# First layer's memory attention by blocks of queries, between the tiles of the output projection

## The chip, the cores and the metric

One Trainium2 chip, all 8 NeuronCores. Each core runs the same program on its own two of the 16 sequences; nothing is exchanged between cores. The metric is the device time in microseconds of the slowest core, lower is better. TensorE (PE) multiplies matrices into PSUM banks; ScalarE (ACT), VectorE (DVE) and GpSimd (POOL) work on what it leaves; POOL and SyncE (SP) also issue the DMAs.

## What is computed

Two layers; the first mixes tokens by retention, the second by forgetting attention, and both have four heads of cross-attention to 256 memory tokens. The heads' outputs are joined and go through one output projection, with a norm before and after, and an MLP follows.

```python
for i in range(DEPTH):                                   # DEPTH = 2
    h = rmsnorm(x, g_pre_mix[i])
    # layer 0: q, k, v, gate, mq = split(h @ w_in_ret); self_out = retention(...) (768 columns)
    # layer 1: forgetting attention (768 columns)
    mem_out = memory_attention(mq, mem, g_mem[i], w_mem_kv[i])        # 4 heads x 64 = 256 columns
    mixed = concatenate([self_out, mem_out], axis=-1)
    x = x + rmsnorm(mixed @ w_out[i], g_post_mix[i])
    h = rmsnorm(x, g_pre_mlp[i])
    u = relu(h @ w_up[i])
    x = x + rmsnorm((u * u) @ w_down[i], g_post_mlp[i])

def memory_attention(mq, mem, g_mem, w_mem_kv):          # per head:
    s = einsum('bshd,bmhd->bhsm', mq, mk) * 64 ** -0.5   # 256 keys
    return einsum('bhsm,bmhd->bshd', softmax(s), mv)
```

## The kernel before

Everything is kept transposed: features on the 128 partitions, tokens along the free dimension, in four blocks of 512 tokens per sequence. A plan (`make_plan`) writes one list of items in order; five programs, one per engine, walk the same list and each does its part of every item. So the order of the list is the order of work on every engine, and an engine that waits holds up all that it has behind. `P.take(ring, key, *emptied)` gives a buffer or PSUM bank out of a ring in turn, and the next one who takes it waits for the `emptied` events. `P.weight` gives a weight slot and lets POOL load the next weight into it once the last matmul that reads it is done.

In layer 0 the list has, after retention, three stages:

- `mem_attn`: first eight query projections (two pairs of heads `u`, four blocks `b`; eight 128x512 matmuls each, L925, and a copy by ACT, L1326). Then 32 steps, in the order `u`, head of the pair `hh`, query block `qb`, half of the keys `kt`: a score matmul (L985), ACT's exponential out of PSUM (L1265), and two steps later a value matmul (L992). The value weights hold 64 columns of ones, so that the other 64 rows of the same bank are the softmax's sums. After a head's second value matmul ACT takes Ln (L1255) and Exp with scale -1 (L1258) of the sums, into the single buffer `rl`, and DVE multiplies (L1598) into `mixT`, rows 6 and 7. Scores use four banks, the value accumulators two (banks 4 and 5), the probabilities four buffers.
- `out_proj`: for each block `b` of tokens eight tiles `oc`. A tile is eight matmuls (L925), a copy to `hT` by DVE (L1668), a square by ACT (L1407), and a matmul with ones that adds the square to the block's sums (L943), which PE does two tiles later. Matmuls 6 and 7 of a tile read the memory heads of that block. After every tile up to two items of a list `behind` follow: the rstd of a finished block (Ln and Exp on ACT, L1413 and L1416), then eight tails (DVE multiplies, L1484, POOL adds to x, L1707, through three buffers), then the MLP's norm of blocks 0 and 1: squares on ACT (L1233), sums on PE (L952), Ln and Exp (L1225, L1227), products on DVE (L1472). Items of block 0 begin at the fourth tile of block 1, those of block 1 at the sixth tile of block 2. The block's sums use banks 4 and 5 in turn, and a bank is freed by the last tail of the block that used it.
- `mlp`: up projection (L1148) and down projection (L1158).

In layer 1 memory heads are already mixed into the forgetting attention (`fox`); that code is not touched. `u2hi` is one large SBUF tile used by turns: the output weights lie in its first half, `mqT` (the memory queries) at columns 8192 to 12287, and the squares of the norm (`G0` to `G7`) there too, once the queries are done with.

## Time and profile before

| | |
|---|---|
| median of 3 runs | 3803.12 us (3797.73, 3803.12, 3890.99) |
| profiled execution | 3794.41 us |
| its span on the slowest core (core 2) | 3792.9 us |
| spans of the 8 cores | 3777.5 to 3792.9 us |
| granted TensorE clock, mean of the span | 0.960 to 0.964 |
| HBM | 368.17 MB read, 19.92 MB written, 102 GB/s over the span |

The views that are used below: the page (busy time of every engine over the span); the stretches (busy time of each engine between two instants, the number of instructions, and the mean granted clock, where 1.00 is 2.4 GHz and 0.5 is 1.2 GHz); the timeline (start, duration, engine, line, operation, what is written and read, how many in a row, and, in brackets, how long the engine sat idle before and who released it). A busy PE isn't a PE at its peak: matmuls overlap, and a row's 0.38 us is longer than the distance to the next matmul.

### The profile page before, as it was taken

How to read it: one execution, taken by the hardware profiler on the slowest of the kernel's cores; microseconds unless marked ns; L12 is line 12 of the kernel's file. 1: busy time of each engine (PE TensorE's matmuls, PEld its weight loads, DVE VectorE, ACT ScalarE, POOL GpSimd, SP SyncE). 2: the span in 40 equal slices, each digit the busy share in tenths (PEclk: the TensorE clock that was granted, in tenths of full speed). 3: DMA queues.
4: the chain of work that ended last, by engine and by line, in shares of the span. 5: the costliest groups of instructions: out<-in, count | busy, mean ns of one | idle time of the engine just before them, and what ended most of it. 6: DMA issues, size and time to landing. Idle time of an engine off the chain costs nothing.

```text
span 3792.9 us, 60111 instructions; the slowest of 8 cores (3777.5 to 3792.9 us)
## 1 busy us (share of the span) xinstructions
PE 3457.6 (91%) x19120; PEld 1662.4 (44%) x19120; DVE 1480.9 (39%) x2481; ACT 1749.6 (46%) x3212; POOL 820.3 (22%) x1077
## 2 busy tenths in 40 slices
PE   2888999999899999999949989999999998999996
PEld 1454344444444534444425534444444454444442
DVE  4664442342633335223236635324244332442412
ACT  2666532231688863222226774313237888432210
POOL 1354221212100012112125622212130000221211
PEclk9898899999999999999969979999999999999998
DMA  7344045555100104566464421555531002054654
GB/s 191 64 85 79 4 70 73 76 93 80 16 11 13 24 12 59 73 110 123 71 160 82 90 53 17 76 72 76 73 59 16 13 13 32 6 76 72 120 76 89
DMA packets 138797, 246.22 MB, mean 65 GB/s; under 512 B 19520, under 2 KB 21696, under 8 KB 138496
## 3 DMA queue, kind: packets, MB, share of 16 engines
q0 software_dynamic: 94176, 171.48, 31.7%
q1 hardware_dynamic: 44320, 70.89, 6.6%
q8 instruction: 168, 2.75, 0.3%
q14 instruction: 133, 1.09, 0.1%
HBM read 368.17 MB, written 19.92 MB: 102 GB/s over the span
## 4 chain that ended last, share of the span: by engine, by line
PE 78%; DVE 5%; ACT 5%; issue 5%; DMA 4%; POOL 1%; SPq 1%; DVEq 0%; ACTq 0%; POOLq 0%
PE pb L1148 23%; PE pb L1158 23%; PE pb L925 9%; PE pb L1135 5%; PE pb L1093 4%; PE pb L1110 4%; PE pb L1083 2%; DMA mixT_s<-scrF 2%; PE pb L1008 2%; ACT scrB L1296 1%; PE pb L952 1%; DMA wr_s<-wall 1%; DVE hT_s L1472 1%; ACT rl_s L1255 1%; DVE scrF L1484 1%
## 5 line engine op out<-in xcount | busy, mean ns | idle before, releaser
L1148 PE MATMUL pb<-hT_s,wr_s 128*128 128x512 bf16 x4096 | 895.6, 381 | 5.9 <-DMA wr_s<-wall 5.6
L1693 POOL DMA_DIRECT2D wr_s<-wall x570 | 305.8, 536 | 1991.6 <-PE pb L1158 758.7
L1148 PEld LDWEIGHTS pb<-hT_s,wr_s 128*128 128x128 bf16 x4096 | 402.3, 98 | 496.6 <-issue 20.3
L1420 ACT ACTIVATE scrB<-pb 128x512 bf16<-128x512 f32 x512 | 304.5, 597 | 574.0 <-PE pb L1148 552.2
L1296 ACT ACTIVATE scrB<-pb 128x512 bf16<-128x512 f32 (+3 forms) x1024 | 485.7, 546 | 119.0 <-PE pb L1113 46.6
L1158 PE MATMUL pb<-mixT_s,wr_s 128*128 128x512 bf16 x2048 | 461.6, 379 | 0.5 <-DMA wr_s<-wall 0.5
L1158 PE MATMUL pb<-u2hi_s,wr_s 128*128 128x512 bf16 x2048 | 454.9, 379 | 1.2 <-DMA wr_s<-wall 1.2
L1426 ACT ACTIVATE scrB<-pb 128x512 bf16<-128x512 f32 x128 | 76.4, 597 | 777.8 <-DVE hT_s L1678 777.8
L1135 PE MATMUL pb<-scrB,u2hi_s 128*128 128x512 bf16 x960 | 335.3, 352 | 53.4 <-ACT scrB L1296 40.6
L1678 DVE CAST hT_s<-pb 128x512 bf16<-128x512 f32 x128 | 82.5, 686 | 727.7 <-PE pb L1158 727.7
L1158 PEld LDWEIGHTS pb<-u2hi_s,wr_s 128*128 128x128 bf16 x2048 | 200.3, 98 | 243.1 <-issue 1.7
L1158 PEld LDWEIGHTS pb<-mixT_s,wr_s 128*128 128x128 bf16 x2048 | 200.3, 98 | 242.4 <-issue 1.4
L925 PE MATMUL pb<-mixT_s,u2hi_s 128*128 128x512 bf16 x1024 | 246.6, 386 | 0.0
L925 PE MATMUL pb<-hT_s,wr_s 128*128 128x512 bf16 x832 | 212.0, 401 | 22.0 <-ACT scrF L1337 10.8
L1673 DVE TENSOR_TENSOR u2hi_s<-scrB 128x512 bf16<-128x512 bf16 x256 | 118.3, 465 | 276.1 <-ACT scrB L1420 276.0
L1110 PE MATMUL pb<-rsd,u2hi_s 68*128 68x512 bf16 (+3 forms) x640 | 219.6, 351 | 5.1 <-DVE small_s L1630 4.9
L1673 DVE TENSOR_TENSOR mixT_s<-scrB 128x512 bf16<-128x512 bf16 x256 | 143.9, 562 | 198.8 <-ACT scrB L1420 198.2
L1707 POOL TENSOR_TENSOR xT_s<-xT_s,scrF 128x512 f32<-128x512 f32 x112 | 139.2, 1264 | 361.6 <-DVE scrF L1484 361.6
L1663 DVE TENSOR_TENSOR mixT_s<-pb,rl_s 64x512 bf16<-64x512 f32 x128 | 88.1, 689 | 314.2 <-ACT rl_s L1258 314.0
L1472 DVE SCALAR_TENSOR_TENSOR hT_s<-xT_s,cst_s,rsd 128x512 bf16<-128x512 f32 x224 | 152.9, 746 | 90.8 <-ACT rsd L1227 90.8
L1484 DVE SCALAR_TENSOR_TENSOR scrF<-hT_s,cst_s,pb 128x512 f32<-128x512 bf16 x224 | 164.5, 742 | 47.1 <-DMA outT<-scrF 29.9
L1135 PEld LDWEIGHTS pb<-scrB,u2hi_s 128*128 128x128 bf16 x960 | 94.1, 98 | 185.1 <-issue 134.5
(189 smaller groups left out, 4128.1 us busy)
## 6 DMA issues: line engine op xcount, KB each, us to landing
wr_s<-wall POOLq DMA_DIRECT2D x570, 256.0 KB, 3.9
mixT_s<-scrF SPq DMA_DIRECT2D x192, 128.0 KB, 2.4
outT<-scrF SPq DMA_DIRECT2D x64, 256.0 KB, 3.1
u2hi_s<-wall POOLq DMA_DIRECT2D x62, 256.0 KB, 5.8
xT_s<-xT SPq DMA_DIRECT2D x4, 2048.0 KB, 23.2
xT_s<-xT SPq DMA_DIRECT2D x32, 256.0 KB, 5.8
mixT_s<-wall POOLq DMA_DIRECT2D x22, 256.0 KB, 8.6
u2hi_s<-rtab SPq DMA_DIRECT2D x32, 128.0 KB, 3.6
```

What stands on the lines that cost most here:

```text
L925: ins = pe.matmul(pb[:], lhsT=wu[:, k, :], rhs=src(k), start=k == 0, stop=k == NCH - 1)
L1093: ins = pe.matmul(bank[:], lhsT=wu[:, k, :], rhs=hT[:, k, bsl(b)], start=k == 0, stop=k == 7)
L1110: ins = pe.matmul(sc[:, 0:wd], lhsT=at("kx", s, p)[0:68, hh, tsl(kt)], rhs=qx(("qx", s, p, qb))[0:68, hh, BLK - wd:BLK], start=True, stop= ...
L1135: pe.matmul(ob[:, BLK - wd:BLK], lhsT=v, rhs=at("fp", s, i - AHEAD)[:, 0:wd], start=kt == 0, stop=fox_last(tile)).then_inc(*M.at("fpv", (s ...
L1148: ins = pe.matmul(pb[:], lhsT=wu[:, k, :], rhs=hT[:, k, bsl(b)], start=k == 0, stop=k == 7)
L1158: ins = pe.matmul(acc[b][:], lhsT=wu[:, k, :], rhs=u2T(f, b), start=f == 0, stop=f == 31)
L1296: act.activation(out=pt[:, 0:wd], in_=at("fs", s, i)[:, 0:wd], func=AF.Exp, scale=0.125).then_inc(*M.at("fex", (s, i)))
L1420: act.activation(out=r[:], in_=at("up", *k)[:], func=AF.Relu).then_inc(*M.at("relu", tuple(k)))
L1472: dve.scalar_tensor_tensor(out=hT[:, c, bsl(db)], in0=xT[:, c, bsl(b)], scalar=gcol(gi, l, c), in1=at("nrs", s, l, gi, b)[:], op0=ALU.mult ...
L1484: dve.scalar_tensor_tensor(out=t[:], in0=y, scalar=gcol(gi, l, oc), in1=rs, op0=ALU.mult, op1=ALU.mult).then_inc(*M.at("tst", (s, l, gi, b ...
L1673: dve.tensor_tensor(out=u2T(f, b), in0=r[:], in1=r[:], op=ALU.mult).then_inc(*M.at("u2", tuple(k)))
L1693: pool.dma_start(out=buf[slot], in_=wall_d[wall_idx[unit]]).then_inc(*M.at(f"w_{slot}", n, 16))
```

## The change

The steps of memory attention in layer 0 are ordered by query block instead of by head, and a head is split into two items: scores (two score matmuls, two exponentials) and values (two value matmuls, Ln, Exp, product). The four heads of query block 0 stand between the query projections (`mem_first`). The heads of block b + 1 stand between the tiles of the output projection's block b, for b = 0 to 2: scores ahead of even tiles, values ahead of odd ones. The fourth block of the output projection has none. To make room in PSUM, the value accumulator is bank 6 alone, and the norm's sums of blocks 0 and 1 in layer 0 use bank 7 alone; the query projections use banks 0 to 3 instead of 0 and 1. As `mqT` is now live longer, the squares `G0` to `G7` move to columns 12288 and up. The number of matmuls, ACT, DVE and POOL operations and DMAs is the same.

```diff
-PB = ("bank0", "bank1")
+MO = ("bank6",)
+NB = ("bank7",)
-def mem_steps():
-    return [(u, hh, qb, kt) for u in range(2) for hh in range(2) for qb in range(NBLK) for kt in range(2)]
+def mem_heads(qb):
+    return [(u, hh, qb) for u in range(2) for hh in range(2)]
@@ norm_sq
-            P.take(SM, ("nss", s, l, gi, b), ("nrs", (s, l, gi, b, "ln")))
+            P.take(NB if l == 0 and gi == 2 and b < 2 else SM, ("nss", s, l, gi, b), ("nrs", (s, l, gi, b, "ln")))
@@ make_plan
-    def mem_attn(s, l):
-        for u in range(2):
-            for b in range(NBLK):
-                P.take(PB, ("mq", s, l, u, b), ("mqc", (s, l, u, b)))
-                P.add("mq", s, l, u, b)
-            P.weight(W3, ("mq", l, u), s, ("mq", (s, l, u, 3)))
-        n = len(mem_steps())
-        for i in range(n + 2):
-            if i < n:
-                u, hh, qb, kt = mem_steps()[i]
-                if kt == 0:
-                    P.take(OB, ("mo", s, l, u, hh, qb), ("mix", (s, l, 6 + u, hh, qb)))
-                    P.take(RL, ("rl", s, l, 6 + u, hh, qb), ("mix", (s, l, 6 + u, hh, qb)))
-                P.take(P4, ("ms", s, l, i), ("mex", (s, l, i)))
-                P.take(BS, ("mp", s, l, i), ("mpv", (s, l, i)))
-            P.add("ma", s, l, i)
+    def mem_query(s, u, b):
+        P.take(P4, ("mq", s, 0, u, b), ("mqc", (s, 0, u, b)))
+        P.add("mq", s, 0, u, b)
+        if b == 3:
+            P.weight(W3, ("mq", 0, u), s, ("mq", (s, 0, u, 3)))
+
+    def mem_scores(s, *head):
+        for kt in range(2):
+            P.take(P4, ("ms", s, *head, kt), ("mex", (s, *head, kt)))
+            P.take(BS, ("mp", s, *head, kt), ("mpv", (s, *head)))
+        P.add("ms", s, *head)
+
+    def mem_values(s, u, hh, qb):
+        P.take(MO, ("mo", s, u, hh, qb), ("mix", (s, 0, 6 + u, hh, qb)))
+        P.take(RL, ("rl", s, 0, 6 + u, hh, qb), ("mix", (s, 0, 6 + u, hh, qb)))
+        P.add("mv2", s, u, hh, qb)
+
+    def mem_first(s):
+        mem_query(s, 0, 0)
+        mem_query(s, 1, 0)
+        rest = [(u, b) for b in range(1, NBLK) for u in range(2)]
+        for head in mem_heads(0):
+            mem_scores(s, *head)
+            for _ in range(2):
+                if rest:
+                    mem_query(s, *rest.pop(0))
+                    if len(rest) % 2:
+                        mem_values(s, *head)
+            if not len(rest) and head[:2] == (1, 1):
+                mem_values(s, *head)
@@ out_proj
             for oc in range(8):
+                if l == 0 and b + 1 < NBLK:
+                    (mem_values if oc % 2 else mem_scores)(s, *mem_heads(b + 1)[oc // 2])
                 P.take(P4, ("op", s, l, oc, b), ("osq", (s, l, oc, b)))
@@ make_plan, layer 0
-                mem_attn(s, l)
+                mem_first(s)
@@ build_once
-            buf[f"G{i}"] = u2hi[:, 8192 + i * BLK:8192 + (i + 1) * BLK]
+            buf[f"G{i}"] = u2hi[:, 12288 + i * BLK:12288 + (i + 1) * BLK]
@@ pe_program
+            def ms(s, u, hh, qb):
+                p0 = 64 * hh
+                w.wait_ge("mkc", (s, 0, u))
+                w.wait_ge("mqc", (s, 0, u, qb))
+                for kt in range(2):
+                    sc = spot("ms", s, u, hh, qb, kt)
+                    pe.matmul(sc[:], lhsT=mkT[p0:p0 + 64, 0, u, tsl(kt)], rhs=mqT[p0:p0 + 64, u, bsl(qb)],
+                              start=True, stop=True).then_inc(*M.at("ms", (s, u, hh, qb, kt)))
+
+            def mv2(s, u, hh, qb):
+                ob = spot("mo", s, u, hh, qb)
+                w.wait_ge("mvd", (s, 0, 1, 1))
+                for kt in range(2):
+                    w.wait_ge("mex", (s, u, hh, qb, kt))
+                    ins = pe.matmul(ob[:], lhsT=mvaug[:, 0, kt, u, 64 * hh:64 * hh + 128], rhs=at("mp", s, u, hh, qb, kt)[:],
+                                    start=kt == 0, stop=kt == 1)
+                ins.then_inc(*M.at("mpv", (s, u, hh, qb)))
@@ act_program: at "ms" the two exponentials, at "mv2" Ln and Exp of the sums; dve_program: at "mv2" the product
...
```

## Rows read from the trace of the kernel before

**Rows 1.** The page, busy time of each engine over the span.
```profile
PE 3457.6 (91%) x19120; PEld 1662.4 (44%) x19120; DVE 1480.9 (39%) x2481; ACT 1749.6 (46%) x3212; POOL 820.3 (22%) x1077
```

**Rows 2.** Stretches of layer 0: queries, attention, blocks 2 and 3; attention of sequence 1.
```profile
core 2: us, PE busy (x) PEld busy (x) DVE busy (x) ACT busy (x) POOL busy (x), PEclk, DMA share, GB/s
345.20:361.70 16.50, 16.50 (x66) 6.89 (x65) 0.69 (x1) 5.50 (x9) 5.93 (x10) 0.84 0.67 91
361.70:399.70 38.00, 32.11 (x65) 6.57 (x65) 9.63 (x14) 35.53 (x63) 0.53 (x1) 0.58 0.18 31
...
431.20:449.90 18.70, 17.70 (x82) 7.70 (x80) 12.05 (x19) 10.15 (x19) 6.12 (x5) 1.00 0.00 1
449.90:475.60 25.70, 19.85 (x83) 8.13 (x82) 15.87 (x25) 12.46 (x23) 9.83 (x8) 0.93 0.01 2
...
2229.50:2267.80 38.30, 32.48 (x65) 6.63 (x65) 9.63 (x14) 35.79 (x63) 0.53 (x1) 0.57 0.11 17
```

**Rows 3.** Timeline of memory attention, sequence 0: PE, ACT and DVE.
```profile
start us, us, engine line op out<-in xcount [idle before <-releaser]
...
372.52 0.60 PE L985 MATMUL pb<-u2hi_s,mkT_s 64*128 64x512 bf16 x1
...
373.06 0.61 PE L992 MATMUL pb<-scrB,mvaug_s 128*128 128x512 bf16 x1
...
390.56 1.09 ACT L1265 ACTIVATE scrB<-pb 128x512 bf16<-128x512 f32 x2
...
391.67 0.59 ACT L1255 ACTIVATE rl_s<-pb 64x512 f32<-64x512 f32 x1
...
392.35 0.63 ACT L1258 ACTIVATE rl_s<-rl_s 64x512 f32<-64x512 f32 x1
...
393.01 1.08 ACT L1265 ACTIVATE scrB<-pb 128x512 bf16<-128x512 f32 x2
393.09 0.68 DVE L1598 TENSOR_TENSOR mixT_s<-pb,rl_s 64x512 bf16<-64x512 f32 x1 [1.76 <-ACT rl_s L1258]
```

**Rows 4.** Timeline of the output projection's block 0: product, copy, sum, square.
```profile
402.60 0.69 DVE L1598 TENSOR_TENSOR mixT_s<-pb,rl_s 64x512 bf16<-64x512 f32 x1 [1.50 <-ACT rl_s L1258]
403.33 0.69 DVE L1668 CAST hT_s<-pb 128x512 bf16<-128x512 f32 x1
...
405.83 0.38 PE L943 MATMUL pb<-scrB,cbf_s 128*128 128x512 bf16 x1
...
407.78 0.38 PE L943 MATMUL pb<-scrB,cbf_s 128*128 128x512 bf16 x1
...
408.05 0.69 DVE L1668 CAST hT_s<-pb 128x512 bf16<-128x512 f32 x1 [1.25 <-PE pb L925]
408.83 0.60 ACT L1407 ACTIVATE scrB<-pb 128x512 bf16<-128x512 f32 x1 [1.35 <-DVE hT_s L1668]
```

**Rows 5.** Timeline of block 2: squares, the norm's products, a block's rstd.
```profile
435.49 0.59 ACT L1407 ACTIVATE scrB<-pb 128x512 bf16<-128x512 f32 x1
...
435.96 2.18 ACT L1233 ACTIVATE u2hi_s<-xT_s 128x512 bf16<-128x512 f32 x4
...
445.53 2.73 DVE L1472 SCALAR_TENSOR_TENSOR hT_s<-xT_s,cst_s,rsd 128x512 bf16<-128x512 f32 x4
...
449.45 0.66 ACT L1413 ACTIVATE pb<-pb,cst_s 128x512 f32<-128x512 f32 x1
...
450.20 0.58 ACT L1416 ACTIVATE pb<-pb 128x512 f32<-128x512 f32 x1
```

**Rows 6.** Timeline of PE in block 3, sequences 0 and 1.
```profile
459.17 0.38 PE L943 MATMUL pb<-scrB,cbf_s 128*128 128x512 bf16 x1 [3.34 <-DVE scrF L1484]
459.38 3.36 PE L925 MATMUL pb<-mixT_s,u2hi_s 128*128 128x512 bf16 x8
...
2319.47 1.89 PE L925 MATMUL pb<-mixT_s,u2hi_s 128*128 128x512 bf16 x8
...
2328.72 0.38 PE L943 MATMUL pb<-scrB,cbf_s 128*128 128x512 bf16 x1 [3.33 <-DVE scrF L1484]
```

More of the change, by code:

```diff
@@ L1179, in pe_program @@
                     project(("mq", s, l, u, b), ("mq", l, u), s, lambda c: hT[:, c, bsl(b)], "mq", norm_ready(s, l, b))
-                elif kind == "ma":
-                    ma(*k)
+                elif kind == "ms":
+                    ms(*k)
+                elif kind == "mv2":
+                    mv2(*k)
                 elif kind == "proj":
@@ L1327, in act_program @@
                         *M.at("mqc", (s, l, u, b)))
-                elif kind == "ma":
-                    ma(*k)
+                elif kind == "ms":
+                    for kt in range(2):
+                        pt = spot("mp", *k, kt)
+                        w.wait_ge("ms", (*k, kt))
+                        act.activation(out=pt[:], in_=at("ms", *k, kt)[:], func=AF.Exp, scale=0.125).then_inc(
+                            *M.at("mex", (*k, kt)))
+                elif kind == "mv2":
+                    s, u, hh, qb = k
+                    w.wait_ge("mpv", (s, u, hh, qb))
+                    attn_end(("mo", s, u, hh, qb), at("mo", s, u, hh, qb), s, 0, 6 + u, hh, qb)
                 elif kind == "rsin":
@@ L1590, in dve_program @@
                         *M.at("mvd", (s, l, u, kt)))
-                elif kind == "ma":
-                    s, l, i = k
-                    if i >= 2:
-                        u, hh, qb, kt = MSTEPS[i - 2]
-                        if kt == 1:
-                            p0 = 64 * hh
-                            w.wait_ge("rl", (s, l, 6 + u, hh, qb, "exp"))
-                            dve.tensor_tensor(out=mixT[p0:p0 + 64, 6 + u, bsl(qb)], in0=at("mo", s, l, u, hh, qb)[p0:p0 + 64, :],
-                                              in1=rl[p0:p0 + 64, :], op=ALU.mult).then_inc(*M.at("mix", (s, l, 6 + u, hh, qb)))
+                elif kind == "mv2":
+                    s, u, hh, qb = k
+                    p0 = 64 * hh
+                    w.wait_ge("rl", (s, 0, 6 + u, hh, qb, "exp"))
+                    dve.tensor_tensor(out=mixT[p0:p0 + 64, 6 + u, bsl(qb)], in0=at("mo", s, u, hh, qb)[p0:p0 + 64, :],
+                                      in1=rl[p0:p0 + 64, :], op=ALU.mult).then_inc(*M.at("mix", (s, 0, 6 + u, hh, qb)))
                 elif kind == "rot":
```

28 lines of the change are left out of this document (removed).

## The prediction, made before the change was built

> **What bounds the kernel now.** I read the page first: TensorE (PE) is busy 91% of the span, ScalarE (ACT) 46%, and the profiled execution took 3794.41 us [rows 1]. So only stretches in which PE isn't fed are worth anything. Next, the busy time by stretch over the part of layer 0 that the diff touches, which runs once per sequence [rows 2]. In the 16.5 us of the query projections PE works without a gap. In the 38.0 us of memory attention that follow, ACT is busy 35.5 us and the granted clock is 0.58, so most of that stretch runs at the 1.2 GHz level: 64 score and value matmuls are stretched over a stage that ACT sets. The second sequence repeats it (38.3 us, ACT 35.8, clock 0.57). In the output projection behind it the clock is back at 1.00 and ACT is busy about half of the time (10.15 of 18.7 us). The stage to shorten is therefore bound by ACT, the next one by PE, with ACT half idle; the change lays the one over the other. Last I read the timeline of both, for the order within a head and within a tile [rows 3, 4], for the normalization work between the tiles [rows 5], and for PE's waits in block 3 [rows 6].
>
> A head takes 2.45 us of ACT in steady state (390.56 to 393.01): two exponentials in 1.09 us, Ln, and Exp 0.68 us behind it; the product on VectorE (DVE) starts 0.74 us after that Exp begins and 0.11 after it ends, which is what a hop from one engine to the next costs [rows 3]. A tile of the output projection takes 1.95 us (sum matmul at 405.83, the next at 407.78), nine matmuls, so 0.216 us each; DVE's copy is followed 0.78 us later by ACT's square [rows 4].
>
> **What the change removes.** 12 of the 16 heads leave the ACT-bound stage. The four heads of query block 0 stay ahead of the output projection, put between query projections, which PE bounds: per head 16 query matmuls and 4 of the head, 20 x 0.216 = 4.3 us of PE, against 2.45 us of ACT for the head and two copies of 0.6, together 3.7 us. So of this part PE pays only for 12 added matmuls until the last head's scores, 2.6 us, beyond the 16.5 us of before [rows 2]: the last scores start at 361.7 + 2.6 = 364.3. The last head isn't covered. Its exponentials queue behind the last query copy, and then come values, Ln and Exp; the next head's exponentials can start only 3.8 us later (0.75 + 1.09 + 0.1 + 0.6 + 0.1 + 0.68 + 0.5), at 368.1.
>
> **What it adds to blocks 0 to 2.** Each pair of tiles now holds one head. PE's own work is 22 x 0.216 = 4.75 us per pair, from 18 x 0.216 = 3.9. But ACT and DVE take their work in the order written, and this makes a ring. Count from the start of a head's exponentials. They end at 1.09; values start a hop later at 1.19, the second of the two matmuls starts at 1.41 and ends at 1.79; Ln at 1.89; Exp at 2.57; DVE's product at 3.31; the copy of the odd tile stands behind it and starts 0.73 us later, at 4.04 (402.60 to 403.33) [rows 4]; its square 0.78 later at 4.82; and the next head's exponentials stand behind that square, 0.47 us later (435.49 to 435.96) [rows 5]: 5.29 us. The other branch, the even tile: PE goes from the values over the odd tile, a sum, the next scores and the even tile, 19 matmuls after the second value, so that the last of them starts at 5.51 and ends at 5.89; copy at 6.0, square at 6.78, and Ln may start 0.47 later, at 7.25. With a pair of c us that is 7.25 - c into the next pair, and it is 3.4 us from Ln to the next exponentials, so c = 7.25 - c + 3.4, which gives 5.3 too. I take 5.3 us a pair: PE waits some 0.5 us of it for the exponentials, ACT is busy about 3.6 us of it.
>
> A score or value matmul may cost PE more than 0.216. At the low clock score and value followed each other 0.54 us apart (372.52 to 373.06) [rows 3], where a tile's matmuls are 0.43 apart (eight in 3.36) [rows 6]: 0.11 more. Four of them per pair would add 0.44 us to the even branch and 0.2 to c. In the changed kernel two scores or two values stand together among a tile's matmuls, which follow each other without a gap [rows 4], so I stay at 5.3 and keep 5.5 for the range; below 4.75 nothing can go.
>
> Block 0: four pairs, 21.2, and 1.1 for the first, whose tile needs the last head's product of block 0: 22.3 us. Block 1: ACT's two operations for the rstd of block 0's sums, 0.75 apart [rows 5], stand ahead of a head's exponentials, 1.15; the tails on DVE delay later copies, 0.3; two squares at the end, 2 x 0.53 (four in 2.18) [rows 5], 1.0: 23.7 us. Block 2: six squares in its first pair, 2.75; the rstd of the norm, 1.15; eight products of the norm on DVE (four in 2.73) [rows 5], 1.7, and the rstd of block 1, 1.1; together 27.9 us.
>
> So the exponentials after block 2 would stand at 368.1 + 73.9 = 442.0, and PE, which runs 1.8 us ahead of them, enters block 3 at 440.2. Before it did so at 449.9 [rows 2]: 9.7 us gained. In the second sequence: 2229.5 + 2.6 + 3.8 + 73.9 - 1.8 = 2308.0, from 2319.5 [rows 2, 6]: 11.5 us.
>
> Block 3 has the same tiles and items as before. Its first sum waited 3.3 us in either sequence, [rows 6], for the last of block 1's eight tails to leave the bank that it wants, and the matmuls behind it ran slow once (eight in 3.36 us). Four of those tails are now spread over tiles of 2.65 us instead of 1.95, so that GpSimd's additions keep up and the last tail comes earlier against PE; I expect about 1.2 us of the wait to stay. That is 2 us twice and 1.5 us once, 5.5 us.
>
> **What is free.** The buffers of the squares move to another part of u2hi_s, which nothing reads at that time; the norm's sums now use one bank for two blocks, 20 us apart; the accumulator of values is one bank instead of two, and is emptied 2.9 us after it is written, while the next head writes 5.3 us later. The same number of DMAs is issued, on the same queues. The first up-weights now load while the output projection runs, as before. The query projections use four banks instead of two; they were not waiting for banks.
>
> **The sum.** 9.7 + 11.5 + 5.5 = 26.7 us, taken as 27: 3794.4 - 27 = 3767.4 in terms of the profiled execution. The lowest of the runs shown is 3.3 us above that execution and the median 8.7 us; I add 5 us and forecast 3772. Its own range, with pairs of 5.1 to 5.5 us and the 5.5 us of block 3 in doubt, is 3762 to 3784.
>
> **The clock, weighed.** In block 2 of before PE is short of work for a microsecond now and then, and the clock stays at 1.00; in block 3, with the 3.3 us wait, it is 0.93 [rows 2, 6]. In the changed blocks no wait is longer than about 1.5 us, so the sum uses the 2.4 GHz level throughout. The Trainium skill speaks against this in "TensorE: Matmul & The Clock Gate", section "A second HAM failure mode: psum-queue depth-cycling": a kernel whose TensorE idled briefly between groups of matmuls, as it cycled through PSUM banks, oscillated between the two clock levels and lost throughput. By that rule the interleaved blocks would be slow ones, which is the last rival below.
>
> **The rivals.**
> PE sets the pair (4.75 us), if DVE and ACT overlap better than the ring says, and the norm's items are hidden: three blocks are then 12 x 4.75 + 1.1 + 8 x 0.216 = 59.8 us instead of 73.9, 14.1 less, twice: 3744. For it speaks that ACT has 1.7 us of slack in a pair; against it that each hop of the ring is read from a row. Chance 0.13.
> The ring is longer, 6.0 us: some hops are worse when DVE, ACT and GpSimd are all in use, or the tails' waits for GpSimd get into it. 24 pairs x 0.7 = 17 us: 3789. For it: 3.3 us waits of just that kind exist [rows 6]. From 6.4 us a pair on, nothing is left of the gain. Chance 0.22.
> The gain is given back: the MLP behind has another limit, or block 3 waits longer. 3797. Against it: PE is the engine that the rest waits for, 91% busy [rows 1], and the stretch ends with PE's work. Chance 0.06.
> The other side: the clock drops in blocks 0 to 2. At the low level's pace of above, 0.43 and 0.54 us a matmul, a pair is 18 x 0.43 + 4 x 0.54 = 9.9 us, 4.6 more, 24 times: 110 us, so 3882. It decides from about six of the 24 pairs on (27 / 4.6). The gaps of half a microsecond per pair speak for it, the 1.00 in block 2, where PE also waits, against it. Chance 0.04.
> The forecast keeps 0.55.
>
> **The numbers.** The range 3752 to 3797 leaves out most of the first rival (0.09), the clock (0.04) and about 0.05 of the others. A measurement of this kernel tells about 2% from no change, 76 us here. Removing both attention stages at no cost at all would give just that, so faster by over 2% has 0.01; the clock rival ends on the line, so slower has 0.03; within 2% 0.96.
>
> **What would show it.** Score and value matmuls of about 0.38 us instead of 0.60 [rows 3], and a clock near 1.00 from the second half of the queries on. PE idle before the value matmuls, about 0.5 us each time, put down to ACT's exponentials. Blocks of some 22, 24 and 28 us. The first up matmul of sequence 0 near 462, from 475.6. In block 3 a wait of the first sum near 1 us. Pairs at 4.75 us without idle PE would show the first rival, pairs beyond 6 with ACT waiting for DVE the second, matmuls above 600 ns in the blocks the last.

## The result, and the profile after

The changed kernel is a little faster. Its median is 3776.05 us (six runs), that of the kernel before, over six runs of the same call, 3833.98 us; on comparable runs the ratio of after to before is 0.9926 with a 95% interval of 0.9897 to 0.9955, so 0.74% less time, give or take 0.29%. (The medians are further apart than the ratio, because some runs of either kernel had one half of the chip at a lower clock; the ratio leaves those out, and so does everything below.) The profiled execution of after took 3772.98 us, its slowest core 3771.4 us.

The slowest core is a noisy witness for 20 us: which core it is changes from kernel to kernel. Two quieter numbers are used from here on. The mean span of the 8 cores in the profiled execution fell from 3787.0 to 3759.9 us, by 27.1 us. And the **stage**, from ACT's first query copy to the first matmul of the MLP's up projection, is read on each core in both sequences, 16 times per kernel; its median fell from 126.8 to 114.2 us, which is 12.6 us per sequence and 25.2 us of the 27.1.

The page of after, the busy time of each engine over the span, beside [rows 1]: ACT, DVE and POOL did the same work; PE is busy 33 us less with the same number of matmuls, mostly because its score and value matmuls no longer run at the low clock.

```profile
PE 3424.1 (91%) x19120; PEld 1652.8 (44%) x19120; DVE 1478.2 (39%) x2481; ACT 1747.6 (46%) x3212; POOL 820.4 (22%) x1077
```

Stretches of after on its slowest core, columns as in [rows 2]: queries with the four heads of block 0; then blocks 0, 1 and 2, each from the exponentials of one head to those of the head four pairs later (the last ends where PE enters block 3); then block 3 up to the first up matmul.

```profile
core 1: us, PE busy (x) PEld busy (x) DVE busy (x) ACT busy (x) POOL busy (x), PEclk, DMA share, GB/s
341.70:364.20 22.50, 21.60 (x88) 8.18 (x87) 2.75 (x4) 14.90 (x27) 6.45 (x11) 0.93 0.72 113
364.20:386.70 22.50, 20.72 (x89) 7.61 (x87) 8.80 (x13) 13.46 (x25) 0.00 (x0) 1.00 0.03 5
386.70:411.10 24.40, 21.84 (x92) 8.10 (x90) 13.98 (x21) 15.98 (x29) 9.45 (x8) 1.00 0.00 0
411.10:437.00 25.90, 20.08 (x85) 7.87 (x86) 12.82 (x21) 18.30 (x34) 2.65 (x3) 1.00 0.00 1
437.00:458.80 21.80, 18.05 (x83) 7.84 (x82) 14.19 (x22) 11.11 (x20) 7.73 (x7) 1.00 0.05 14
```

The stretch of 38.0 us with a clock of 0.58 in [rows 2] is gone. On this core and in this sequence its work lies in blocks with a clock of 1.00, in which no engine is busy all the time: PE 92%, 90% and 78%, ACT 60%, 65% and 71%.

One pair of tiles on the timeline of after (start, duration, engine, line, what is written and read, idle time before and releaser; L1341 exponentials, L1010 values, L1276 and L1279 Ln and Exp, L1612 the product, L1682 the copy, L1424 the square):

```profile
370.14 0.60 ACT L1424 ACTIVATE scrB<-pb 128x512 bf16<-128x512 f32 x1 [1.83 <-DVE hT_s L1682]
370.64 1.08 ACT L1341 ACTIVATE scrB<-pb 128x512 bf16<-128x512 f32 x2
...
371.37 0.87 PE L1010 MATMUL pb<-scrB,mvaug_s 128*128 128x512 bf16 x2 [1.15 <-ACT scrB L1341]
...
372.39 0.59 ACT L1276 ACTIVATE rl_s<-pb 64x512 f32<-64x512 f32 x1 [0.18 <-PE pb L1010]
373.07 0.63 ACT L1279 ACTIVATE rl_s<-rl_s 64x512 f32<-64x512 f32 x1
...
373.80 0.69 DVE L1612 TENSOR_TENSOR mixT_s<-pb,rl_s 64x512 bf16<-64x512 f32 x1 [2.99 <-ACT rl_s L1279]
...
374.53 0.69 DVE L1682 CAST hT_s<-pb 128x512 bf16<-128x512 f32 x1
...
375.31 0.60 ACT L1424 ACTIVATE scrB<-pb 128x512 bf16<-128x512 f32 x1 [1.61 <-DVE hT_s L1682]
375.81 1.08 ACT L1341 ACTIVATE scrB<-pb 128x512 bf16<-128x512 f32 x2
```

This is the ring of the prediction, hop by hop. Counted from the exponentials at 370.64: Ln at 1.75, Exp at 2.43, product at 3.16, copy at 3.89, square at 4.67, next exponentials at 5.17 us. In this pair Ln waits for the values. In the later pairs of blocks 0 and 1 it starts right behind the even tile's square instead, 1.9 to 2.3 us after the exponentials, which is the prediction's other branch:

```profile
377.46 0.60 ACT L1424 ACTIVATE scrB<-pb 128x512 bf16<-128x512 f32 x1 [0.57 <-DVE hT_s L1682]
378.08 0.59 ACT L1276 ACTIVATE rl_s<-pb 64x512 f32<-64x512 f32 x1
```

Pairs with no work of the norm on ACT take 5.17 to 5.56 us (the first one of all 6.45), the others 6.6 to 8.0.

PE's waits around block 3 in after, beside [rows 6]: the last head's values, block 1's last tail, and the last square.

```profile
434.37 0.86 PE L1010 MATMUL pb<-scrB,mvaug_s 128*128 128x512 bf16 x2 [2.58 <-ACT scrB L1341]
...
444.03 0.38 PE L961 MATMUL pb<-scrB,cbf_s 128*128 128x512 bf16 x1 [1.24 <-DVE scrF L1501]
...
458.57 0.38 PE L961 MATMUL pb<-scrB,cbf_s 128*128 128x512 bf16 x1 [2.51 <-ACT scrB L1424]
```

The wait of 3.34 us is now 1.24 us on this core; over the 8 cores it is, in this sequence, 1.24 four times and 0.78 four times.

The 0.78 doesn't mean that the tail came earlier: on those cores PE came later. The granted clock fell behind the wait of 2.57 us in block 2, to 0.57 between 430 and 434 us on core 0, and the tile behind the values took 2.89 us there, against 1.89 (435.07) on core 1. PE of core 0:

```profile
430.78 1.07 PE L1010 MATMUL pb<-scrB,mvaug_s 128*128 128x512 bf16 x2 [2.57 <-ACT scrB L1341]
431.65 2.89 PE L943 MATMUL pb<-mixT_s,u2hi_s 128*128 128x512 bf16 x8
```

Of the 16 stages (8 cores, two sequences) six have no such fall and take 113.5 to 113.6 us; seven have this one, 114.2 to 114.9 us; three have one in block 1 behind a wait of some 1.7 us, 115.5 to 115.8 us. (The stages also start up to 0.9 us apart; with the starts lined up the fall costs 0.7 to 1.0 us in block 2 and 1.5 us in block 1.)

### The profile page after: what moved, and what is told of

It reads as the page before. It is cut to its first block, busy times and chain, and to the rows that moved or that the text cites. A ratio compares the mean times of both kernels' runs of the same rounds, so it can differ in the third digit from the quotient of the medians.

```text
span 3771.4 us, 60111 instructions; the slowest of 8 cores (3745.6 to 3771.4 us)
## 1 busy us (share of the span) xinstructions
PE 3424.1 (91%) x19120; PEld 1652.8 (44%) x19120; DVE 1478.2 (39%) x2481; ACT 1747.6 (46%) x3212; POOL 820.4 (22%) x1077
## 4 chain that ended last, share of the span: by engine, by line
PE 77%; ACT 5%; DVE 5%; issue 5%; DMA 5%; SPq 2%; POOL 1%; DVEq 0%; ACTq 0%; POOLq 0%
PE pb L1177 23%; PE pb L1167 23%; PE pb L943 9%; PE pb L1154 5%; PE pb L1112 4%; PE pb L1129 4%; DMA mixT_s<-scrF 2%; PE pb L1102 2%; PE pb L1027 1%; ACT scrB L1305 1%; DMA wr_s<-wall 1%; PE pb L970 1%; ACT rl_s L1276 1%; DVE hT_s L1489 1%; DMA outT<-scrF 1%
## 5 line engine op out<-in xcount | busy, mean ns | idle before, releaser
L1707 POOL DMA_DIRECT2D wr_s<-wall x570 | 305.7, 536 | 1993.8 <-PE pb L1177 759.4
L1154 PE MATMUL pb<-scrB,u2hi_s 128*128 128x512 bf16 x960 | 335.2, 352 | 53.4 <-ACT scrB L1305 40.6
## 6 DMA issues: line engine op xcount, KB each, us to landing
mixT_s<-scrF SPq DMA_DIRECT2D x192, 128.0 KB, 2.3
u2hi_s<-rtab SPq DMA_DIRECT2D x32, 128.0 KB, 4.6
```

The costliest lines, as they stand in the source:

```text
L1154: pe.matmul(ob[:, BLK - wd:BLK], lhsT=v, rhs=at("fp", s, i - AHEAD)[:, 0:wd], start=kt == 0, stop=fox_last(tile)).then_inc(*M.at("fpv", (s ...
L1707: pool.dma_start(out=buf[slot], in_=wall_d[wall_idx[unit]]).then_inc(*M.at(f"w_{slot}", n, 16))
```

## The experiments

Three questions were open: whether the ring of ACT and DVE really sets the pair, or PE; where the 12.6 us per sequence come from; and what holds block 3's first sum. The ten kernels of the experiments, with before and after, in one table, with the median of the 16 stages and the mean span of the 8 cores in the profiled execution:

| kernel | stage, us | mean span, us |
|---|---|---|
| before | 126.8 | 3787.0 |
| after | 114.2 | 3759.9 |
| e1_scores_early | 108.1 | 3746.5 |
| e2_filler (from before) | 126.65 | 3786.4 |
| e3_not_between | 122.95 | 3773.5 |
| e4_before_third_bank (from before) | 127.55 | 3787.3 |
| e5_after_queries | 123.85 | 3779.0 |
| e6_early_third_bank | 109.5 | 3750.1 |
| e7_act_copies | 107.9 | 3748.4 |
| e8_product_twice | 122.5 | 3780.2 |
| e9_even_tiles | 109.7 | 3751.4 |
| e10_copies_and_bank | 106.2 | 3746.8 |

The mean spans follow twice the stage within some 4 us; that is their scatter. Where no ratio is given below, the stage alone is read. Part of a stage's scatter is the granted clock: a fall of it behind a wait of PE lengthens a stage by some 0.7 to 1.8 us, so stages with and without one are told apart where it matters.

**Does the ring set the pair? Scores one tile earlier.** From after: a head's scores and exponentials are issued right behind the values of the head before, so that the exponentials no longer stand behind the odd tile's square.

```diff
             for oc in range(8):
                 if l == 0 and b + 1 < NBLK:
-                    (mem_values if oc % 2 else mem_scores)(s, *mem_heads(b + 1)[oc // 2])
+                    heads = [h for q in range(1, NBLK) for h in mem_heads(q)]
+                    n = 4 * b + oc // 2
+                    if b == 0 and oc == 0:
+                        mem_scores(s, *heads[0])
+                    if oc % 2:
+                        mem_values(s, *heads[n])
+                        if n + 1 < len(heads):
+                            mem_scores(s, *heads[n + 1])
```

> The changed kernel with a head's two score matmuls and exponentials moved one tile earlier, right behind the values of the head before, so that the exponentials no longer stand behind the odd tile's square. Theory 'ring': a pair of tiles took 5.3 to 5.6 us because ACT, DVE and ACT again follow each other in the written order; without that link PE's own work sets it, 22 matmuls and some 0.2 us of weight loads, 4.9 to 5.0 us, and the norm's squares no longer delay a head. Blocks 0 to 2 then take about 63 us instead of 74.6, the stage from the first query copy to the first up matmul about 103 us instead of 114, twice: 3750 us where the changed kernel has 3773. Theory 'PE': the pair is set by PE (score and value matmuls with their weight loads exposed); nothing changes, 3773 us within 4.

The ratio to before is 0.9906 (0.9869 to 0.9943), and the stage 108.1 us. Timeline of this kernel, ACT and PE (L1348 exponentials, L1017 values, L1431 squares):

```profile
378.02 1.09 ACT L1348 ACTIVATE scrB<-pb 128x512 bf16<-128x512 f32 x2
...
379.47 0.60 ACT L1431 ACTIVATE scrB<-pb 128x512 bf16<-128x512 f32 x1 [0.36 <-DVE hT_s L1689]
...
380.18 0.59 PE L1017 MATMUL pb<-scrB,mvaug_s 128*128 128x512 bf16 x2
...
382.97 1.09 ACT L1348 ACTIVATE scrB<-pb 128x512 bf16<-128x512 f32 x2
...
385.13 0.59 PE L1017 MATMUL pb<-scrB,mvaug_s 128*128 128x512 bf16 x2
...
387.94 1.08 ACT L1348 ACTIVATE scrB<-pb 128x512 bf16<-128x512 f32 x2
```

The exponentials stand 4.95 us apart, pair after pair, and the value matmuls show no idle time in brackets: PE has become the bound of the pairs without the norm's work. Nothing but the place of scores and exponentials in the order differs from after, where such a pair took 5.2 to 5.6 us with PE idle, so the order did set it. The stage stopped short of the 103 us expected, because PE still waits in blocks 2 and 3: 1.88 us for a square, 0.56 for the value bank, 1.19 for the last head's product and 2.12 us for block 1's last tail.

**The same ring, made longer.** From after: DVE does each head's product of blocks 1 to 3 twice, the second behind the first. DVE is far from full there (8.80 of 22.5 us in block 0 of after), so if DVE's place in the ring didn't count, the work would vanish in idle time.

```diff
+                    if qb > 0:
+                        dve.tensor_tensor(out=mixT[p0:p0 + 64, 6 + u, bsl(qb)], in0=at("mo", s, u, hh, qb)[p0:p0 + 64, :],
+                                          in1=rl[p0:p0 + 64, :], op=ALU.mult).then_inc(*M.at("mixa", (s, 0, 6 + u, hh, qb)))
+                        w.wait_ge("mixa", (s, 0, 6 + u, hh, qb))
                     dve.tensor_tensor(out=mixT[p0:p0 + 64, 6 + u, bsl(qb)], in0=at("mo", s, u, hh, qb)[p0:p0 + 64, :],
                                       in1=rl[p0:p0 + 64, :], op=ALU.mult).then_inc(*M.at("mix", (s, 0, 6 + u, hh, qb)))
```

> The changed kernel in which DVE multiplies the output of the twelve heads between the tiles twice, the second after the first, which adds 0.69 us and about 0.17 us between the two to DVE for each pair of tiles; nothing else changes. Theory 'ring': this lies in the ring, so a pair goes from 5.3 to about 6.1 us, twelve pairs add 8 to 10 us, the stage is 122 to 124 us instead of 114.2 and the time 16 to 20 us more. Theory 'PE': DVE has time to spare beside PE; the stage stays within 1 us of 114.2.

Timeline of this kernel, ACT and DVE (L1613 and L1616 the two products, L1686 the copy):

```profile
391.01 1.08 ACT L1341 ACTIVATE scrB<-pb 128x512 bf16<-128x512 f32 x2
...
394.18 0.68 DVE L1613 TENSOR_TENSOR mixT_s<-pb,rl_s 64x512 bf16<-64x512 f32 x1 [2.42 <-ACT rl_s L1279]
...
394.97 0.68 DVE L1616 TENSOR_TENSOR mixT_s<-pb,rl_s 64x512 bf16<-64x512 f32 x1
395.58 0.67 DVE L1686 CAST hT_s<-pb 128x512 bf16<-128x512 f32 x1
396.35 0.60 ACT L1424 ACTIVATE scrB<-pb 128x512 bf16<-128x512 f32 x1 [2.26 <-DVE hT_s L1686]
396.84 1.08 ACT L1341 ACTIVATE scrB<-pb 128x512 bf16<-128x512 f32 x2
```

The second product starts 0.79 us after the first, and the pair takes 5.83 us here, against 5.41 for the same pair of after; each of the eleven distances between exponentials is longer than there, by 0.4 to 1.2 us. The stage is 122.5 us, 8.3 us more than after, or 0.69 us for each of the 12 heads: most of the 0.79 is paid. (A part is the clock's, which falls one to three times in each of these stages; the two with one fall, 121.9 us, against those of after with one in block 2, 114.2 to 114.9, give 0.6 us a head.) Work on an engine that is idle more than half of the time was not free, because of where it stands.

**Was it the clock or ACT that made the attention stage long? Fillers.** From before: two matmuls that nobody reads are added to each of the 32 attention steps, so that PE isn't short of work.

```diff
+                    if i == 0:
+                        w.wait_ge("rfin", (s, 5, 3))
+                    for _ in range(2):
+                        pe.matmul(buf["bank7"][:], lhsT=ones_bf, rhs=hT[:, 0, bsl(qb)], start=True, stop=True)
```

> The kernel before, with two matmuls of 512 columns added to every step of memory attention in layer 0 (64 steps in all); they write to a bank that nobody reads. It keeps TensorE busy there, so that its clock should stay at the 2.4 GHz level. Theory 'ACT': the stage of 38 us is 16 heads of 2.45 us on ACT whatever the clock; it stays at 38 to 40 us, the first tiles behind it gain 1 to 2 us, and the time is that of the kernel before within 5 us. Theory 'clock': the change gained because it keeps TensorE from the 1.2 GHz level; the stage falls below 32 us and the time by 12 us or more.

The ratio to before is 1.0002 (0.9985 to 1.0019). The stretch of memory attention in this kernel, columns as in [rows 2]:

```profile
361.70:399.70 38.00, 35.29 (x128) 9.87 (x128) 9.74 (x15) 34.67 (x61) 0.00 (x0) 1.00 0.12 22
```

and two heads of it on the timeline:

```profile
372.53 1.08 ACT L1269 ACTIVATE scrB<-pb 128x512 bf16<-128x512 f32 x2
...
374.97 1.08 ACT L1269 ACTIVATE scrB<-pb 128x512 bf16<-128x512 f32 x2
```

The granted clock went from 0.58 to 1.00, and a head still takes 2.44 us of ACT, beside 2.45 in [rows 3]; the last product comes 54.1 us after the first query copy (before 53.4, medians of 16). So the low clock in memory attention was a symptom: ACT set it. But it ran on into the first tiles behind: from block 0's first square to block 1's it is 13.4 us here and 15.4 us before. The stage doesn't show these 2 us, because attention ends 0.7 us later and because the clock falls in block 3, behind the wait of 3.3 us, in all 16 stages here and in 7 of 16 before. So most of what the change gains is the overlap, and up to 2 of the 12.6 us are tiles that no longer start at the low clock.

**Which half of the change brings what?** From after, once with the heads of blocks 1 to 3 back ahead of the output projection (with two accumulator banks), once with the heads of block 0 moved behind the queries.

```diff
-MO = ("bank6",)
+MO = ("bank6", "bank7")
...
-                if l == 0 and b + 1 < NBLK:
-                    (mem_values if oc % 2 else mem_scores)(s, *mem_heads(b + 1)[oc // 2])
...
                 mem_first(s)
+                heads = [h for q in range(1, NBLK) for h in mem_heads(q)]
+                for i in range(len(heads) + 1):
+                    if i < len(heads):
+                        mem_scores(s, *heads[i])
+                    if i:
+                        mem_values(s, *heads[i - 1])
```

> The changed kernel with the heads of query blocks 1 to 3 ahead of the output projection instead of between its tiles (four heads stay between the query projections; the values have two banks, 6 and 7, so that a head doesn't wait for the bank of the one before). Theory: overlap counts head by head. Four heads are hidden behind the queries, twelve take 2.45 us each on ACT, 29.4 us; the stage from the first query copy to the first up matmul is 120 to 123 us, between the 126.8 of the kernel before and the 114.3 of the changed one, so that about a third of the gain stands: 3789 to 3793 us. Rival: the order by blocks and the heads between the queries bring most of the gain; the stage is below 117 us and the time within 6 us of the changed kernel.

Its ratio to before is 0.999 (0.9976 to 1.0004), which tells no gain; the stage, 122.95 us, is as expected. By the stage the four heads between the queries, taken first, are worth 3.85 us per sequence, and the remaining 8.75 us come with the heads between the tiles.

```diff
-        mem_query(s, 0, 0)
-        mem_query(s, 1, 0)
-        rest = [(u, b) for b in range(1, NBLK) for u in range(2)]
-        for head in mem_heads(0):
-            mem_scores(s, *head)
...
+        for u in range(2):
+            for b in range(NBLK):
+                mem_query(s, u, b)
+        first = mem_heads(0)
+        for i in range(len(first) + 1):
+            if i < len(first):
+                mem_scores(s, *first[i])
+            if i:
+                mem_values(s, *first[i - 1])
```

> The changed kernel with the four heads of query block 0 behind all eight query projections instead of between them; the other twelve stay between the tiles. Theory: this half of the gain is separate from the other; four heads at 2.45 to 2.9 us (one bank for the values) take the place of 2.6 us of matmuls and some 2 us of waiting, so the stage from the first query copy to the first up matmul is 118 to 121 us instead of 114.2. Rival: only the heads between the tiles count; it stays at 114 to 115 us.

The stage is 123.85 us, some 3 to 6 us worse than expected. The timeline of PE in this kernel shows why:

```profile
360.87 1.01 PE L1007 MATMUL pb<-scrB,mvaug_s 128*128 128x512 bf16 x2 [2.30 <-DVE mixT_s L1609]
...
364.38 1.01 PE L1007 MATMUL pb<-scrB,mvaug_s 128*128 128x512 bf16 x2 [1.54 <-DVE mixT_s L1609]
...
369.81 3.60 PE L940 MATMUL pb<-mixT_s,u2hi_s 128*128 128x512 bf16 x8
```

With nothing between them, the heads wait for the one accumulator bank until DVE has emptied it: 3.51 us a head (360.87 to 364.38) instead of 2.45. The granted clock is 0.65 from 356 to 370 us and 0.76 in the 8 us after, and the first tile of the output projection takes 3.60 us for eight matmuls instead of 1.89. So this run is not a clean measure of one half: the single bank is free only where something stands between the heads, as the changed kernel has it.

**What holds block 3's first sum? The bank alone.** The prediction named the bank that block 1's last tail frees, and GpSimd's additions behind that tail. From before: the sums of block 3 go to a bank that is free.

```diff
-                    P.take(OS, ("oss", s, l, b), ("tst", (s, l, 1, b, 7)))
+                    P.take(("bank6",) if l == 0 and b == 3 else OS, ("oss", s, l, b), ("tst", (s, l, 1, b, 7)))
```

> The kernel before with one edit: in layer 0 the sums of the output projection's block 3 go to bank 6 instead of sharing bank 5 with block 1. Theory 'bank': the wait of 3.3 us in block 3 was for block 1's last tail to leave that bank; it disappears, in both sequences, the stage is 2.5 to 4 us shorter and the time 5 to 8 us lower. Theory 'adds': the wait came from the tails' buffers and GpSimd's additions holding up DVE; it stays within 1 us of 3.3 at the same place or the next tiles, and the time doesn't move.

The wait of 3.34 us for the bank is gone, and the stage is 127.55 us: nothing gained, nor in the stages with a fall of the clock in block 3 alone (15 of 16, 126.7 to 128.8 us; before 7 of 16, 126.7 to 128.0). Timeline of this kernel (L1707 GpSimd's additions, L1484 tails, L1668 copies, L952 the norm's sums):

```profile
452.28 9.83 POOL L1707 TENSOR_TENSOR xT_s<-xT_s,scrF 128x512 f32<-128x512 f32 x8 [14.58 <-DVE scrF L1484]
...
458.55 0.75 DVE L1484 SCALAR_TENSOR_TENSOR scrF<-hT_s,cst_s,pb 128x512 f32<-128x512 bf16 x1 [0.45 <-POOL xT_s L1707]
459.22 1.28 DVE L1668 CAST hT_s<-pb 128x512 bf16<-128x512 f32 x2
...
461.25 1.10 PE L952 MATMUL pb<-u2hi_s,cbf_s 128*128 128x512 bf16 x2 [2.59 <-ACT u2hi_s L1233]
```

GpSimd adds eight times in one go, 1.23 us each, and a tail waits for it to free one of the three buffers; two tiles' copies stand behind that tail in DVE's queue, ACT's squares behind the copies, the norm's squares behind those, and PE waits 2.59 us for them. The wait had only moved.

**The copies alone.** From the kernel with the scores earlier: ACT does the copies of block 3's first four tiles.

```diff
...
+                    if l == 0 and b == 3 and oc < 4:
+                        w.wait_ge("op", (s, l, oc, b))
+                        act.activation(out=hT[:, oc, bsl(b)], in_=at("op", s, l, oc, b)[:], func=AF.Copy).then_inc(
+                            *M.at("ocpa", (s, l, oc, b)))
+                    else:
+                        w.wait_ge("ocp", (s, l, oc, b))
                     act.activation(out=sq[:], in_=at("op", s, l, oc, b)[:], func=AF.Square).then_inc(
...
-                    w.wait_ge("op", (s, l, oc, b))
-                    dve.tensor_copy(out=hT[:, oc, bsl(b)], in_=at("op", s, l, oc, b)[:]).then_inc(*M.at("ocp", (s, l, oc, b)))
+                    if not (l == 0 and b == 3 and oc < 4):
+                        w.wait_ge("op", (s, l, oc, b))
+                        dve.tensor_copy(out=hT[:, oc, bsl(b)], in_=at("op", s, l, oc, b)[:]).then_inc(*M.at("ocp", (s, l, oc, b)))
```

> The kernel with scores one tile earlier, and in layer 0 ACT instead of DVE copies the first four tiles of block 3 to hT. There PE waits 2.1 us before block 3's first sum. Theory 'DVE queue': DVE works without a pause from the norm's products of block 2 on, with four copies between eight tails, and whatever waits for it is late; with four copies off its queue, 4 x 0.6 us, the wait falls below 0.7 us, the stage from 108.1 to 106 to 107 us and the time by 3 to 4 us. Theory 'adds': the tails wait for GpSimd's additions through their three buffers; the wait stays above 1.5 us and the stage at 108.

A miss: the wait is still 2.12 us, the stage 107.9. Timeline of PE, DVE and GpSimd in this kernel (L1516 tails, L1737 additions):

```profile
435.26 7.39 POOL L1737 TENSOR_TENSOR xT_s<-xT_s,scrF 128x512 f32<-128x512 f32 x6 [0.93 <-DVE scrF L1516]
...
436.64 0.75 DVE L1516 SCALAR_TENSOR_TENSOR scrF<-hT_s,cst_s,pb 128x512 f32<-128x512 bf16 x1 [0.26 <-POOL xT_s L1737]
437.86 0.75 DVE L1516 SCALAR_TENSOR_TENSOR scrF<-hT_s,cst_s,pb 128x512 f32<-128x512 bf16 x1 [0.48 <-POOL xT_s L1737]
439.08 0.75 DVE L1516 SCALAR_TENSOR_TENSOR scrF<-hT_s,cst_s,pb 128x512 f32<-128x512 bf16 x1 [0.48 <-POOL xT_s L1737]
...
440.09 0.38 PE L969 MATMUL pb<-scrB,cbf_s 128*128 128x512 bf16 x1 [2.12 <-DVE scrF L1516]
```

With the copies away from DVE, the tails wait for GpSimd instead, three times, and the last one comes no earlier. The distance from GpSimd's second batch of additions to the end of the last tail is 4.57 us here (435.26 to 439.83), and it is 4.57 us in after too (439.20 to 443.77), where DVE still does the copies. DVE and GpSimd of after:

```profile
439.20 7.40 POOL L1721 TENSOR_TENSOR xT_s<-xT_s,scrF 128x512 f32<-128x512 f32 x6 [1.87 <-DVE scrF L1501]
...
443.02 0.75 DVE L1501 SCALAR_TENSOR_TENSOR scrF<-hT_s,cst_s,pb 128x512 f32<-128x512 bf16 x1 [0.20 <-POOL xT_s L1721]
```

From the third tail on, GpSimd's rate and the three buffers set the last one.

**Bank alone, and bank with copies, on the better kernel.** From the kernel with the scores earlier (e6) and from that with the copies on ACT as well (e10), the same edit: block 3's sums in the bank of the value accumulator.

```diff
-                    P.take(OS, ("oss", s, l, b), ("tst", (s, l, 1, b, 7)))
+                    P.take(MO if l == 0 and b == 3 else OS, ("oss", s, l, b), ("tst", (s, l, 1, b, 7)))
```

> The kernel with a head's scores one tile earlier, and in it only this: the sums of block 3 go to the bank of the value accumulator, which is free by then, so that its first sum doesn't wait for block 1's last tail. If that bank alone holds the stage, the wait of 2.12 us goes and the stage from the first query copy to the first up matmul falls from 108.1 to 106 us. If the tail itself is late, because GpSimd's additions (1.23 us each, eight of them) free its buffers, and VectorE's copies stand behind that tail in its queue, the wait shows up at the next thing that PE needs from this queue, the norm's sums or the next product, and the stage stays between 107.5 and 108.5 us.

PE's timeline in the kernel with the bank alone, at the norm's sums (L977):

```profile
443.20 0.96 PE L977 MATMUL pb<-u2hi_s,cbf_s 128*128 128x512 bf16 x2 [1.80 <-ACT u2hi_s L1261]
```

The wait shows up at the norm's sums, 1.80 us, as in e4. The stage is 109.5 us, outside the 107.5 to 108.5 expected, but the bank isn't what lengthens it: in 11 of the 16 stages the clock falls behind this wait (109.5 to 110.2 us), in the kernel with the scores earlier in 2 of 16 (110.1 and 110.3). Without a fall the two are alike: 107.6 to 108.7 us here, 107.6 to 108.5 there. So the bank alone gains nothing.

> The kernel in which ACT does the copies of block 3's first four tiles, with the sums of block 3 in the value accumulator's bank as well. Alone, the copies moved to ACT left the stage at 107.9 us and the wait at 2.12 us. If bank and copies each keep the late tail in PE's way, so that only both together free PE, the wait is below 0.5 us and the stage 105.5 to 106.3 us, the time some 4 us below that of the kernel with the scores earlier (3752 to 3756). If GpSimd's additions bind through the norm's squares whatever is done to bank and copies, the norm's sums wait some 2 us and the stage stays at 107.5 to 108.5 us.

PE's timeline in the kernel with both, two successive waits, for the last head's product and for the last square (no wait of 0.15 us or more lies between them, on any of the 8 cores):

```profile
435.03 0.38 PE L951 MATMUL pb<-mixT_s,u2hi_s 128*128 128x512 bf16 x1 [1.18 <-DVE mixT_s L1627]
453.96 0.38 PE L969 MATMUL pb<-scrB,cbf_s 128*128 128x512 bf16 x1 [2.51 <-ACT scrB L1437]
```

The stage is 106.2 us, 1.9 less than with neither; its 16 values, 105.8 to 106.6 us, all lie below the lowest of the kernel with neither, 107.6. The late tail reached PE by two ways, through the bank and through the copies behind it, and each way alone was enough to keep PE waiting. This is the shortest stage of all, 20.6 us below before and 8.0 below after; its profiled execution took 3756.76 us. There is no ratio with an interval for it, and neither that time nor its mean span, 3746.8 us, is lower than those of the kernel with the scores earlier, 3756.11 and 3746.5: that it beats that kernel is shown of the stage, not of the whole time.

**Values ahead of even tiles.** From the kernel with the copies on ACT and the scores earlier: values and the next scores stand ahead of even tiles instead of odd ones, with two accumulator banks for blocks 0 and 1, so that each head's product has one tile more until the block that needs it.

```diff
-        P.take(MO, ("mo", s, u, hh, qb), ("mix", (s, 0, 6 + u, hh, qb)))
+        P.take(("bank6", "bank7") if qb < 2 else MO, ("mo", s, u, hh, qb), ("mix", (s, 0, 6 + u, hh, qb)))
...
             if not len(rest) and head[:2] == (1, 1):
+                mem_scores(s, *mem_heads(1)[0])
                 mem_values(s, *head)
...
-                    if b == 0 and oc == 0:
-                        mem_scores(s, *heads[0])
-                    if oc % 2:
+                    if oc % 2 == 0:
                         mem_values(s, *heads[n])
                         if n + 1 < len(heads):
                             mem_scores(s, *heads[n + 1])
```

> The kernel with scores one tile earlier and ACT's copies, and every head one tile earlier still: values and the next scores stand ahead of even tiles, the first of these scores ahead of the last values of block 0's heads, and the values of blocks 0 and 1 have two banks. Theory: what PE still waits for is the last head of a block: 1.5 us behind the queries, 0.5 us at the first tile, 0.4 us at block 2 and 1.2 us at block 3; most of that goes, so the stage is 103 to 104 us and the time 5 to 6 us lower than with the copies alone. Rival: PE and ACT are full, and what is taken from one wait appears at the next: within 1 us of the stage with the copies alone.

A miss as well: 109.7 us, 1.8 more than without it (ratio to before 0.993, 0.9901 to 0.9959). PE of this kernel at the end of block 2 and in block 3:

```profile
432.73 0.38 PE L950 MATMUL pb<-mixT_s,u2hi_s 128*128 128x512 bf16 x1 [1.47 <-DVE mixT_s L1626]
434.14 0.58 PE L968 MATMUL pb<-scrB,cbf_s 128*128 128x512 bf16 x1 [1.04 <-ACT scrB L1436]
441.63 0.38 PE L968 MATMUL pb<-scrB,cbf_s 128*128 128x512 bf16 x1 [1.94 <-DVE scrF L1515]
```

and of its core 4, where PE hadn't been slowed by a fall of the clock just before:

```profile
438.59 0.38 PE L968 MATMUL pb<-scrB,cbf_s 128*128 128x512 bf16 x1 [3.34 <-DVE scrF L1515]
```

The heads run 1 to 4 us earlier through blocks 1 and 2, but the last head's product comes later still against PE (1.47 us of wait, from 1.19), and a new wait of 1.04 us for a square follows. The wait for the last tail grew from 2.12 to 3.34 us in 11 of the 16 stages; it is some 2 us only in the five in which the clock fell just before, so that PE came later. In stages that begin alike the last tail is over 94.0 us after the first query copy, 1.1 us later than without the edit (92.9), and stages without a fall of the clock take 108.8 to 109.5 us, against 107.7 to 108.5. So of the 1.8 us some 1.1 are the last tail's, which the edit moved back, and the rest is the clock's; which item ahead of the tail is to blame was not taken apart.

## Why the prediction was right or wrong

**The resolution was wrong, and with it the chances.** The forecast of 3772 us lies 4 us from the median, inside its range, and the gain has the predicted sign and size. But the step "a measurement of this kernel tells about 2% from no change" is false: the interval is 0.9897 to 0.9955, a half-width of 0.29%, about 11 us. A forecast of 3772 against 3803 is 0.8% less and stands well outside such an interval, so it was a forecast of "faster" and should have been called that; the 0.96 on "within 2%", as no change that can be told, was counted with a bound seven times too coarse, and the change that was measured is one that can be told. Two of the three times shown ahead of the prediction, 3797.73 and 3803.12, are 0.14% apart, which spoke against 2%.

**The sum.** Predicted 26.7 us. The stage gained 25.2 us over the two sequences, the mean span 27.1, the profiled execution 21.4 (3794.41 to 3772.98). The last goes by the slowest core, which is another one in each. The falls of the clock, for which the sum had no term, took back some 0.6 us a stage on average.

**The ring, right to 0.15 us a hop in the pair shown.** Predicted Ln at 1.89, Exp 2.57, product 3.31, copy 4.04, square 4.82, next exponentials 5.29; measured 1.75, 2.43, 3.16, 3.89, 4.67, 5.17. The 0.12 to 0.15 us arise in one place: the first value matmul starts after the first exponential (0.73 us), and only the second waits for the second, so the pair of them ends earlier. Later pairs without the norm's work take 5.3 to 5.6 us, by the even tile's branch, for which 5.3 was predicted. e1 and e8 confirm that this order of ACT and DVE sets the pair. PE's idle time ahead of the values is not the 0.5 us each time that was expected: it is some 0.3 us or less in those later pairs and 0.8 to 2.6 us where squares or rstd stand ahead of the exponentials.

**The blocks.** On core 1, first sequence, from the start of block 1's first exponentials (22.5 us after the first query matmul, predicted 22.9): 22.5, 24.4 and 27.7 us, the last reckoned as in the prediction, to 1.8 us after PE enters block 3; predicted 22.3, 23.7 and 27.9. PE enters block 3 95.3 us after the first query matmul (predicted 95.0, before 104.7), and the first up matmul stands at 458.80, 117.1 us after it (predicted 462 on the time axis of before, 116.8). Block 3 took 21.8 us instead of 25.7; 3.5 had been subtracted and 3.9 came.

**Block 3's wait: the size right, the cause half.** 1.24 us, or 0.78 where PE came later, predicted 1.2. The reason given, the bank and GpSimd's additions, holds as far as e7 shows GpSimd setting the last tail. That GpSimd would keep up did not come: six of the eight additions still run in one go (7.40 us). Missing was the second way from that tail to PE, DVE's copies behind it: e4 and e6 free the bank and gain nothing, e7 frees the copies and gains nothing, and e10 with both gains 1.9 us per sequence.

**The clock, wrong in 10 of 16 stages.** The sum used the 2.4 GHz level throughout, because no wait was to be longer than about 1.5 us. One is 2.58 us, one in the second sequence 1.7 to 1.8 us, and behind them the granted clock fell to the lower level for some eight matmuls in seven stages and in three. The price is 0.7 to 1.5 us where it happened; the other six ran at 1.00. By the rule of the Trainium skill that was weighed there, in "TensorE: Matmul & The Clock Gate", section "A second HAM failure mode: psum-queue depth-cycling", frequent short idle times between groups of matmuls make the clock oscillate. The trace agrees in part: the clock did fall between groups, but at most once in a stage's blocks and behind its longer waits, while the more frequent waits of up to 1.4 us left it at 1.00. In e5, where waits of 2.30, 1.54 and 2.50 us come within 10 us and the single bank sets the pace, it fell to 0.65, and the first tile behind took 3.60 us.

**What was called free.** The single accumulator bank is free in after, as said; e5 gives its price where nothing stands between the heads, about 1 us a head.

**The rivals.** A pair of 4.75 us without idle PE was right as a place to look but not the case: PE was idle. After e1 it became the case, at 4.95. A ring of 6.0 us and the gain given back did not come; the fall of the clock came in small, once in 10 of 16 stages, and at most twice in the 24 pairs of a core, not in the six from which it was to decide.

## What to carry to other kernels

When work that one engine sets is laid between work that another sets, follow a single item round its ring of in-order queues, from start to next start: the longest ring sets the pace, not the busiest engine, and moving one item forward in a queue may add half as much again as the whole overlap brought (here 6.1 us per sequence beside 12.6). A wait with two supports shows no gain when either is taken away alone; before a cause is ruled out by such a run, look where PE waits next and take both away. And state the chances of a change by the measured spread of the runs, not by a round number.

## What was not expected of the hardware

Two score matmuls with 64 rows between tiles of 128 rows cost PE more than two others: on the timeline of after the pair at 367.57 is followed by the next tile at 368.11, 0.54 us, where two matmuls of a tile take 0.43. With 22 matmuls a pair was counted at 4.75 us, and the pairs of e1 in which PE never waits show 4.95: about 0.2 us a pair for going to 64 rows and back.

A granted clock of 0.58 over 38 us cost the kernel before nothing in that stretch, where ACT set the pace: e2 raised it to 1.00, and a head still took 2.44 us. It cost 2 us in the tiles behind (15.4 us of block 0 against 13.4).

In 10 of the 16 stages of after the granted clock fell to the lower level behind a wait of PE of 1.7 to 2.6 us, among matmuls that otherwise follow each other closely; in the other six, which had the wait of 2.57 us too, it did not.
